# Attention block with forget gates and a top-k indexer: logits of two pairs of heads on four array tiles, values without a transpose of y, new orders on all engines

## The chip, the cores and the metric

One Trainium2 chip, all 8 of its cores, in one launch. Every core computes 64 of the 512 rows of the output and all that these rows need; there is no traffic between cores. The metric is the device time of the slowest core in microseconds, as the median of several executions.

## What is computed

The inputs are x (512 x 1024, float32), a vector c and weights. Shortened, with D the head width of 64:

```python
mod = silu(c) @ w_mod + b_mod;  shift, scale, gate = split(mod, 3)
h = rmsnorm(x, norm_gain) * (1 + scale) + shift
q_a, k_a, v_a, f_logit, g_a, q_b, k_b, v_b, q_i, k_i, w_i, g_b = split(h @ w_in)
# group a, 8 heads: forgetting attention
cum_f = cumsum(log_sigmoid(f_logit + b_forget))
p = softmax(causal(q_a k_a / 8 + cum_f[t] - cum_f[s]));  y_a = (p @ v_a) * silu(g_a)
# group b, 8 heads: each query keeps its 128 best keys by an index score
score = sum_h w_i[h] * relu(q_i[h] k_i);  sel = top_k(causal(score), 128)
p = softmax(q_b k_b / 8 - slope * distance, over sel);  y_b = (p @ v_b) * silu(g_b)
out = rmsnorm(x + gate * (concat(y_a, y_b) @ w_out), final_gain)
```

Keys, values, index keys and forget sums are needed for all 512 positions on every core; queries, gates and the output only for the core's own 64 rows. The own rows are always the last 64 of a shifted copy of x, so that all cores run one program.

## The kernel before

**Precision.** The large projections run as float32r products on split operands: a weight unit w of 128 x 1024 becomes w_hi (a rounding copy, ScalarE, L434) and w_lo = w - w_hi (VectorE L743 or GpSimd L411), and three products hi x hi, hi x lo and lo x hi are added up. h is split in the same way (L471, L750). The small products (index, logits, transposes of probs, values) are plain fp32. In the trace a plain fp32 product shows as two matmul records, a float32r product as one.

**Weights.** 45 units (ORDER, L46) of 512 KB come through a ring of 8 slots together with 8 units of the gate weights (RING, GATE_BEHIND). One queue, SP, issues all loads in the order of the ring; a load waits until the slot's last user is through (s_used, s_gs). w_lo is written over the raw unit in its slot. Four units of the output projection (LATE) go to space of their own when unit k7 has been used.

**Stages.**
1. The head (L753 to L785, L1033 to L1066). c is broadcast to all partitions by TensorE and passed through silu; the 8 chunks of x arrive in 4 pieces of 512 KB; ScalarE squares seven chunks, VectorE one, VectorE and GpSimd add them up, TensorE sums over partitions with a column of ones in two rounds (L1049), VectorE makes variances (L772), GpSimd the power -0.5 (L405), TensorE broadcasts the result (L1060), VectorE scales x with it (L780, L786). keep_warm (L1037) issues products of ones whose result nobody reads.
2. For each of 8 chunks k: VectorE sums of mod_in (L726) give scale and shift, ScalarE and VectorE make h_hi, h_f, h_lo, TensorE adds 24 products (L1085, L1093) into all eight banks: one tile `first` with index keys, index weights and forget logits, and seven of the eight key tiles.
3. Units of queries for the own rows (own_unit, L1115, groups qi, qa, qb, ga, gb, 4 units each; the result has own rows on the partitions and is turned by own_transpose, L1126 and L1131), value tiles (value_tile, L1148: v0 and v1 are the values of group a and b, four units and four tiles of 128 keys each), and the last key tile (key_part, L1165).
4. Between them, each put at a place of TensorE's list by hand (L1266 to L1367): index(j), index_fold, logits(p), transposes(p), values(p), y_transpose(n), out_part. Each engine has such a list, and every instruction waits for the semaphores it needs; an engine does not go past a waiting instruction.
5. out_part(p, i) (L1238), the sum of the two halves, gate, residual and the final norm.

**Two heads at once.** A step p of 0 to 7 is a pair of heads: 2p and 2p+1, group a for p < 4. The 64 own queries of head 2p are laid into rows 0 to 63 and columns 0 to 63 of a block-diagonal 128 x 128 tile bd, those of head 2p+1 into rows and columns 64 to 127 (`blocks`, L534, ScalarE, two copies per group), so that one product with the 128 rows of keys gives the logits of both heads, 128 x 512. A float32r product of the bias with a selector goes ahead of it into the same bank:

```python
t_.matmul(acc[:, :], sel[:, j, :], (bias_f if p < 4 else bias_d)[:, :], start=True, stop=False)
t_.matmul(acc[:, :], bd[:, b, j, :], keys[:, p, :], start=False, stop=True).then_inc(s_l, 1)
```

The index products use bd in the same way with ki (L1178). From the logits: mask_logits(p) adds the mask and takes the smallest value (VectorE, L844; there is one bank for logits, so logits(p) waits for mask_logits(p - 1)); soft(p) is exp with the sum of the row (ScalarE, L543); invert(p) makes 1 / sum (VectorE, L849); transposes(p) turns probs in four blocks (L1202); probs_copy(p) (L550); values(p) has pt stationary and vv moving and adds four products (L1213), which gives queries x (two heads' values), of which only the diagonal blocks are of use; y_scale(p) multiplies by 1 / sum (ScalarE, L568); y_transpose(n) turns batches of 4, 3 and 1 steps (L1222); y_gate (L866), y_hi (L580), y_lo (L874) make the operand of out_part.

**Top-k.** VectorE has 16 rounds of two instructions (L834, L836) over the index scores, spread between its other work; mask_copy and with it mask_logits(4) to (7) wait for their end.

## Time and profile before

| | |
|---|---|
| three timed runs, median (lowest to highest) | 195.09 us (194.24 to 196.05) |
| the profiled execution's own time | 195.16 us |
| its span on the slowest core (7), first to last instruction | 193.0 us |
| spans of the 8 cores | 185.9 to 193.0 us |
| TensorE busy on core 7 | 175.2 us in 812 matmul records |
| VectorE, ScalarE, GpSimd busy | 136.2, 103.2, 61.6 us |
| DMA | 39.22 MB, mean 203 GB/s |

The page shows the slowest core. Busy time counts each matmul record with a modelled end, and such records overlap; a row of the chain of waits gives the time by which the path goes on, which for matmuls is the distance from start to start. Idle time of an engine counts only where the chain passes through it.

### The profile page before, as it was taken

To read this page: it belongs to the slowest core of one execution; us is meant where nothing else is said; L and a number is where in the kernel's file an instruction comes from. 1 tells how busy PE (TensorE), PEld (TensorE's weight loads), DVE (VectorE), ACT (ScalarE), POOL (GpSimd) and SP (SyncE) were. 2 spreads that over 40 slices of the span, in tenths; PEclk is the share of its full clock that TensorE was granted. 3 is DMA by queue.
4 is the path that set the end of the run, shared out by engine and by line. 5 is a ranking of instruction groups with operands and counts; after the bars stand their busy time and mean duration, and the time that the engine had idled before them with its cause. 6 is when DMAs were issued, how large, how long until landed. Compare 5 with 4: busy or idle time off the path is not lost.

```text
span 193.0 us, 2333 instructions; the slowest of 8 cores (185.9 to 193.0 us)
## 1 busy us (share of the span) xinstructions
PE 175.2 (91%) x812; PEld 137.5 (71%) x812; DVE 136.2 (71%) x229; ACT 103.2 (53%) x160; POOL 61.6 (32%) x45
## 2 busy tenths in 40 slices
PE   7968999999999599999993999999999998999961
PEld 5658877888886378876670877887887884779850
DVE  0375588888899892496369969799995334679562
ACT  2632245555315579584644539562414928999530
POOL 7900400000000004064404466079232424375611
PEclk9996699999999969999999999999999999999996
DMA  5999999999974341994099624808090379981001
GB/s 156 204 326 323 319 334 326 341 351 330 322 267 152 115 168 42 262 325 132 20 258 290 214 92 116 322 17 311 0 305 25 109 211 286 363 287 54 0 0 54
DMA packets 9964, 39.22 MB, mean 203 GB/s; under 512 B 1121, under 2 KB 1121, under 8 KB 9058
## 3 DMA queue, kind: packets, MB, share of 16 engines
q1 hardware_dynamic: 9954, 39.09, 63.4%
q8 instruction: 6, 0.10, 0.3%
q14 instruction: 4, 0.03, 0.0%
HBM read 38.82 MB, written 0.26 MB: 203 GB/s over the span
## 4 chain that ended last, share of the span: by engine, by line
PE 50%; DVE 6%; DMA 6%; issue 5%; ACT 4%; POOL 0%; POOLq 0%; ACTq 0%
PE bank L1148 20%; PE bank L1115 6%; DMA raw<-w_units 6%; PE bank L1093 4%; PE bank L1238 4%; PE bank L1213 3%; PE bank L1195 3%; PE bank L1085 3%; PE bank L1165 2%; PE bank L1202 2%; DVE mod_in L726 1%; DVE raw L737 1%; PE bank L1194 1%; PE bank L1131 1%; DVE h_lo L750 1%
## 5 line engine op out<-in xcount | busy, mean ns | idle before, releaser
L411 POOL TENSOR_TENSOR w_lo<-raw,w_hi 128x1024 fp32r<-128x1024 f32 (+1 forms) x18 | 45.2, 2517 | 105.2 <-ACT w_hi L434 105.2
L434 ACT ACTIVATE w_hi<-raw 128x1024 fp32r<-128x1024 f32 x41 | 42.3, 1052 | 17.4 <-DMA raw<-w_units 17.3
L743 DVE TENSOR_TENSOR w_lo<-raw,w_hi 128x1024 fp32r<-128x1024 f32 (+1 forms) x24 | 29.6, 1240 | 5.8 <-ACT w_hi L434 5.7
L1148 PE MATMUL bank<-w_lo,h_hi 128*128 128x512 f32 x64 | 28.4, 444 | 0.9 <-POOL w_lo L411 0.9
L1148 PE MATMUL bank<-w_hi,h_lo 128*128 128x512 f32 x64 | 25.4, 396 | 0.0
L1148 PE MATMUL bank<-w_hi,h_hi 128*128 128x512 f32 x64 | 25.3, 396 | 0.0
L471 ACT ACTIVATE h_hi<-x_all,mod_c 128x512 fp32r<-128x512 f32 (+1 forms) x9 | 6.9, 768 | 27.3 <-DVE mod_c L731 23.5
L726 DVE CUSTOM_DVE_ANT_0 mod_in<-mod_in,c_act,x_all 128x1024 f32<-128x1024 f32 x16 | 20.0, 1281 | 0.0
L1115 PE MATMUL bank<-w_lo,h_hi 128*128 128x512 f32 x40 | 16.8, 419 | 0.0
L1115 PE MATMUL bank<-w_hi,h_hi 128*128 128x512 f32 x40 | 15.8, 396 | 0.0
L1148 PEld LDWEIGHTS bank<-w_lo,h_hi 128*128 128x128 f32 x64 | 12.0, 188 | 5.2 <-POOL w_lo L411 1.3
L1085 PE MATMUL bank<-h_hi,w_hi 128*128 128x512 f32 x56 | 14.5, 400 | 1.0 <-ACT h_hi L471 0.9
L1148 PEld LDWEIGHTS bank<-w_hi,h_lo 128*128 128x128 f32 x64 | 12.1, 189 | 3.8 <-issue 1.4
L1085 PE MATMUL bank<-h_lo,w_hi 128*128 128x512 f32 x56 | 14.3, 397 | 0.0
L1085 PE MATMUL bank<-h_hi,w_lo 128*128 128x512 f32 x56 | 14.2, 395 | 0.0
L1148 PEld LDWEIGHTS bank<-w_hi,h_hi 128*128 128x128 f32 x64 | 12.1, 188 | 2.9
L1085 PEld LDWEIGHTS bank<-h_hi,w_hi 128*128 128x128 f32 x56 | 10.3, 188 | 4.3 <-ACT h_hi L471 2.0
L1037 PE MATMUL bank<-ones 128*128 128x128 f32 x70 | 12.4, 347 | 1.0 <-POOL ones L377 1.0
L1037 PEld LDWEIGHTS bank<-ones 128*128 128x128 f32 x70 | 11.4, 254 | 2.5 <-issue 1.5
L1085 PEld LDWEIGHTS bank<-h_lo,w_hi 128*128 128x128 f32 x56 | 10.4, 188 | 2.7 <-DVE h_lo L750 0.2
L1085 PEld LDWEIGHTS bank<-h_hi,w_lo 128*128 128x128 f32 x56 | 10.5, 188 | 2.6
L737 DVE CUSTOM_DVE_ANT_0 raw<-raw,c_act,x_all 128x1024 f32<-128x1024 f32 x8 | 11.2, 1396 | 0.0
(155 smaller groups left out, 307.1 us busy)
## 6 DMA issues: line engine op xcount, KB each, us to landing
raw<-w_units SPq DMA_DIRECT2D x41, 512.0 KB, 7.1
mod_in<-mod_t SPq DMA_DIRECT2D x7, 1024.0 KB, 15.2
raw<-gate_t SPq DMA_DIRECT2D x8, 512.0 KB, 9.3
raw_late<-w_units SPq DMA_DIRECT2D x4, 512.0 KB, 9.1
x_all<-x_in SPq DMA_DIRECT2D x3, 512.0 KB, 8.4
mod_in<-mod_t SPq DMA_DIRECT2D x2, 512.0 KB, 12.2
x_all<-x_in SPq DMA_DIRECT2D x1, 532.0 KB, 4.4
xo<-x_own SPq DMA_DIRECT2D x1, 256.0 KB, 3.3
```

The source lines that it names most:

```text
L411: g.tensor_tensor(lo_of(w)[:, c], raw_of("w", w)[:, c], hi_of(w)[:, c].bitcast(F32), ALU.subtract)\
L434: a.activation(hi_of(w), raw_of("w", w), ACT.Copy).then_inc(s_whi, 1)
L471: ins = a.activation(h_hi[:, k, t], xt[:, k, t], ACT.Identity, scale=mod_c[:, 2, k:k + 1], bias=mod_c[:, 0, k:k + 1])
L726: v.tensor_tensor_reduce(m, m, c_act[:, :], 0.5, sm[:, b:b + 1], ALU.mult, ALU.add, mod_c[:, which, k:k + 1]).then_inc(s_mm, 1)
L737: v.tensor_tensor_reduce(m, m, c_act[:, :], 0.5, sm[:, S_GATE + n:S_GATE + n + 1], ALU.mult, ALU.add, gate_c[:, n:n + 1]).then_inc(s_gs, 1)
L743: v.tensor_tensor(lo_of(w)[:, c], raw_of("w", w)[:, c], hi_of(w)[:, c].bitcast(F32), ALU.subtract)\
L1037: t_.matmul(bank[b][:, 0:P], ones[:, :], ones[:, :], start=True, stop=True)
L1085: ins = t_.matmul(bank[t][:, :], w[:, t * P:(t + 1) * P], h[:, k, 0:SEQ], start=(k == 0 and n == 0), stop=False)
L1093: ins = t_.matmul(bank[t][:, :], w[:, t * P:(t + 1) * P], h[:, k, 0:SEQ], start=False, stop=(n == 2))
L1115: ins = t_.matmul(bank[pj_bank[n]][:, :], h_hi[:, kk, OWN_AT:SEQ + OWN], src[:, k * SEQ:(k + 1) * SEQ], start=(kk == 0 and i == 0), stop=( ...
L1148: ins = t_.matmul(bank[j][:, :], h[:, kk, j * P:(j + 1) * P], src[:, k * SEQ:(k + 1) * SEQ], start=(kk == 0 and n == 0), stop=(kk == KC - ...
L1238: ins = t_.matmul(bank[b][:, 0:width], y_t[:, p, :], src[:, c0:c0 + width], start=(p == 0 and n == 0), stop=(p == PAIRS - 1 and n == 1))
```

## The change

In parts:

1. **Logits.** logits(m), m = 0 to 3, makes two steps p = 2m and 2m+1 at once, in two banks (5, and 4 for group a or 3 for group b). The queries stand in q_t (128 x 3 x 4 x 64) without zeros around them: rows 0 to 63 hold one head, rows 64 to 127 the other. After two bias products of 128 x 128 come four fp32 products of 64 rows by 64 columns, each on its own quarter of the array. A step p holds heads 4m + half and 4m + half + 2; columns of v, g and f, slopes and rows of w_out are put in this order on the host.
2. **Index.** index(n), n = 0 and 1, issues two products of 64 rows by 128 columns, on the upper and the lower half of the rows.
3. **Values.** values(p) has vv stationary and pt moving, so that y comes out with the values' dimension on the partitions; y_transpose and y_scale are gone. invert(p) now also multiplies probs (128 x 512) by 1 / sum on VectorE, and transposes(p) waits for it. Results of four steps stand beside each other in one bank.
4. **Queries.** `queries(n)` is one copy of 128 x 256 in place of the two of `blocks(n)`.
5. **Head.** All eight squares on ScalarE, seven sums on VectorE (one behind the last square), none on GpSimd; one round of column sums into one bank, one instruction for the variances, one broadcast into one bank. x arrives in 5 pieces (2, 2, 2, 1, 1 chunks), each contiguous in DRAM. The first weight unit comes in two halves and is rounded in two halves, the second after h_hi(0). keep_warm has other counts (10, 4, 3, 5, 2, 7 instead of 20, 3, 6, 3). The mask `tri` is made later, in mask_front.
6. **Orders.** New lists for TensorE, ScalarE and VectorE; units v0_3 and v1_0 come earlier in the ring. The final variance is made ahead of the second gain product.

The core of the diff:

```diff
-        idx_bank = [5, 7, 4, 5]
+        idx_bank = [5, 4, 5, 7]
-        y_bank = [4, 4, 4]
-        turned_bank = [T_BANK, 4, 4, 4, 1]
+        y_bank = [7, 4, 7]
+        PV_BANK_OF = [y_bank[n] for n, r in enumerate(y_batch) for _ in r]
+        turned_bank = [T_BANK, T_BANK, 4, 4, 1]
+        def l_bank(p):
+            return L_BANK if p % 2 == 0 else (4 if p < PAIRS // 2 else 3)
...
# on ScalarE
-            tanh(0)
-            square(0)
-            tanh(1)
-            square(1)
...
-            square(7)
-            split_hi(0)
+            tanh(0)
+            tanh(1)
+            for k in range(KC):
+                square(k)
+            split_hi_first()
...
+                a.activation(h_hi[:, k, 0:SEQ], xt[:, k, :], ACT.Identity, ...).then_inc(s_hhi, 1)
                 if k == 0:
+                    loaded(act, "w", 0)
+                    a.activation(w_hi[:, 0, HALF:D_MODEL], raw[:, 0, HALF:D_MODEL], ACT.Copy).then_inc(s_whi, 1)
+                    a.activation(r_bc[:, :], bank[R_BANK][:, :], ACT.Copy).then_inc(s_rs, 1)
...
+            def queries(n):
+                act.wait_ge(s_qt, n + 1)
+                a.activation(q_t[:, n, :, :], bank[turned_bank[n]][:, 0:4 * OWN].rearrange("p (j i) -> p j i", j=4),
+                             ACT.Copy, scale=Q_SCALE if n else 1.0).then_inc(s_qry, 1)
...
# on VectorE
+            for n, (into, other) in enumerate(((0, 1), (2, 3), (0, 2), (4, 5), (0, 4), (0, 6), (0, 7))):
+                dve.wait_ge(s_sq, (2, 4, 4, 6, 6, 7, 8)[n])
+                if into == 0 and n:
+                    dve.wait_ge(s_acc, n)
+                v.tensor_tensor(sq[:, into, :], sq[:, into, :], sq[:, other, :], ALU.add).then_inc(s_acc, 1)
+            dve.wait_ge(s_ss, 1)
+            v.tensor_scalar(var[:, :], bank[0][:, 0:QT], 1.0 / D_MODEL, EPS, ALU.mult, ALU.add).then_inc(s_var, 1)
...
             def invert(p):
                 dve.wait_ge(s_exp, p + 1)
                 v.reciprocal(p_rec[:, p:p + 1], p_sum[:, p:p + 1]).then_inc(s_rec, 1)
+                dve.wait_ge(s_rec, p + 1)
+                v.tensor_scalar(probs[:, p % 2, :], probs[:, p % 2, :], p_rec[:, p:p + 1], None, ALU.mult).then_inc(s_pn, 1)
...
# VectorE's list, from the second index call on (new)
accumulate(2) forget() group_sum(1) accumulate(3) gate_sum(4) gate_sum(5) mask_logits(0) mask_logits(1)
invert(0) invert(1) score_rows() topk_round(0) topk_round(1) mask_logits(2) topk_round(2) mask_logits(3)
... topk_round(15) selected() invert(3) split_lo(gb3) mask_logits(4) mask_logits(5) invert(4) invert(5)
split_lo(out1) group_sum(3) mask_logits(6) gate_mul(0) mask_logits(7) invert(6) invert(7) group_sum(4)
y_gate(0) y_lo(0) split_lo(out3) gate_mul(1) y_gate(1) y_lo(1) y_gate(2) split_lo(out5) split_lo(out7) y_lo(2)
...
# on TensorE
-            def index(j):
...
-                t_.matmul(bank[idx_bank[j]][:, :], bd[:, 0, j, :], ki[:, :], start=True, stop=True).then_inc(s_is, 1)
+            def index(n):
...
+                for j in (2 * n, 2 * n + 1):
+                    r = slice(j % 2 * HEAD, (j % 2 + 1) * HEAD)
+                    t_.matmul(bank[idx_bank[j]][:, :], q_t[r, 0, 2 * n:2 * n + 2, :], ki[r, :],
+                              start=True, stop=True).then_inc(s_is, 1)
...
+            def logits(m):
...
+                for half in range(2):
+                    p = 2 * m + half
+                    t_.matmul(bank[l_bank(p)][:, :], sel[:, p % 4, :], (bias_f if m < 2 else bias_d)[:, :],
+                              start=True, stop=False)
+                for c in range(2):
+                    for half in range(2):
+                        r = slice(half * HEAD, (half + 1) * HEAD)
+                        ins = t_.matmul(bank[l_bank(2 * m + half)][c * OWN:(c + 1) * OWN, :],
+                                        q_t[r, 1 + m // 2, 2 * (m % 2) + c, :], keys[r, 2 * m + c, :],
+                                        start=False, stop=True)
+                        if c == 1:
+                            ins.then_inc(s_l, 1)
...
-                    ins = t_.matmul(bank[PV_BANK][:, 0:P], pt[:, p % 2, j * P:(j + 1) * P], vv[:, j, p, :],
+                    ins = t_.matmul(bank[b][:, p % 4 * P:(p % 4 + 1) * P], vv[:, j, p, :], pt[:, p % 2, j * P:(j + 1) * P],
...
# TensorE's list around the index, and behind the last key part (new; value_tile is V, own_unit is U)
U(0, 0..3) index_weights() V(0, 0, 2) V(0, 0, 1) own_transpose(0) V(0, 0, 0) V(0, 0, 3) index(0) V(0, 1, 1)
V(0, 1, 2) index(1) V(0, 1, 0) V(0, 1, 3) U(1, 0..3) V(0, 2, 1) V(0, 2, 2) V(0, 2, 0) own_transpose(1)
index_fold() logits(0) V(0, 2, 3) logits(1) transposes(0) ...
key_part(0..3) own_transpose(2) values(0) values(1) transposes(2) U(3, 0..2) logits(2) transposes(3)
values(2) U(3, 3) U(4, 0) logits(3) transposes(4) U(4, 1) values(3) own_transpose(3) U(4, 2) transposes(5)
U(4, 3) values(4) values(5) transposes(6) gate_rows() transposes(7) values(6) own_transpose(4) values(7)
out_pair(0..3)
...
# end
+                if part:
+                    dve.wait_ge(s_ft, 1)
+                    v.tensor_scalar(fin_s[:, 2:3], bank[5][:, 0:1], 1.0 / D_MODEL, EPS, ALU.mult, ALU.add).then_inc(s_fv2, 1)
                 v.tensor_tensor(fin[:, c], fin[:, c], fgain[:, c], ALU.mult).then_inc(s_fg, 1)
```

## Rows read from the trace of the kernel before

**Rows 1.** The page: busy time by engine; granted clock and rate in 40 slices (core 7).

```profile
PE 175.2 (91%) x812; PEld 137.5 (71%) x812; DVE 136.2 (71%) x229; ACT 103.2 (53%) x160; POOL 61.6 (32%) x45
...
PEclk9996699999999969999999999999999999999996
...
GB/s 156 204 326 323 319 334 326 341 351 330 322 267 152 115 168 42 262 325 132 20 258 290 214 92 116 322 17 311 0 305 25 109 211 286 363 287 54 0 0 54
```

**Rows 2.** Cores: span and mean granted clock, of cores 1, 5 and 7.

```profile
core 1: 192.0 us, clock 0.963
...
core 5: 185.9 us, clock 0.983
...
core 7: 193.0 us, clock 0.966
```

**Rows 3.** Stretches of core 1, core 5 and core 7: width, then TensorE busy.

```profile
153.00:163.00 10.00, 8.28 (x43) 6.06 (x41) 3.89 (x5) 4.66 (x8) 2.97 (x2) 1.00 0.84 244
...
107.00:153.00 46.00, 46.00 (x216) 36.53 (x216) 35.45 (x69) 25.60 (x39) 21.72 (x9) 1.00 0.45 157
...
94.00:107.00 13.00, 8.90 (x38) 5.97 (x37) 8.58 (x10) 7.17 (x10) 4.73 (x2) 1.00 0.84 229
```

**Rows 4.** Timeline of TensorE, core 7, at 106 us: start, length, idle before.

```profile
106.15 0.46 PE L1131 MATMUL bank<-ident,qrow 64*128 64x64 f32 x4 [3.23 <-DVE qrow L830]
```

**Rows 5.** Chain of work, core 1, behind 97 us: start, length, what.

```profile
97.57 9.23 DMA raw<-w_units
...
106.82 1.07 ACT w_hi L434
...
107.96 2.38 POOL w_lo L411
```

**Rows 6.** Timeline of the head, core 1.

```profile
14.76 0.63 ACT L438 ACTIVATE sq<-x_all 128x512 f32<-128x512 f32 x1 [1.56 <-DMA x_all<-x_in]
...
15.90 1.05 PE L1049 MATMUL bank<-ones,sq 128*128 128x1 f32 x8 [2.90 <-DVE sq L710]
...
17.70 0.69 DVE L710 TENSOR_TENSOR sq<-sq 128x512 f32<-128x512 f32 x1
...
18.44 1.87 PE L1049 MATMUL bank<-ones,sq 128*128 128x1 f32 x8 [0.30 <-DVE sq L710]
...
20.16 2.91 PE L1037 MATMUL bank<-ones 128*128 128x128 f32 x12
...
20.71 2.40 POOL L405 TENSOR_TENSOR rstd<-var,power 128x2 f32<-128x2 f32 x2 [10.96 <-DVE var L772]
...
22.86 1.60 PE L1060 MATMUL bank<-ident,rstd 128*128 128x128 f32 x8
23.96 0.96 DVE L780 TENSOR_TENSOR x_all<-x_all,bank 128x256 f32<-128x256 f32 x2 [1.88 <-PE bank L1060]
...
26.88 0.69 DVE L750 TENSOR_TENSOR h_lo<-h_f,h_hi 128x512 fp32r<-128x512 f32 x1 [0.82 <-ACT h_f L479]
```

**Rows 7.** Groups by form, TensorE, core 7: count, busy time, mean ns.

```profile
L1195 PE MATMUL bank<-keys,bd 128*128 128x512 f32 x16 | 8.2, 592 | 0.0
```

**Rows 8.** Chain of work, core 7, 163 to 168 us.

```profile
163.18 0.23 PE bank L1194
163.41 0.86 PE bank L1195 x2
164.27 0.39 PE bank L1131 x4
164.66 1.13 PE bank L1115 x4
...
167.32 0.44 PE bank L1222 x4
```

**Rows 9.** Groups by form, VectorE, core 7.

```profile
L1028 DVE TENSOR_SCALAR fin<-fin,fin_s 128x512 f32<-128x512 f32 x1 | 0.5, 489 | 0.7 <-POOL fin_s L422 0.7
```

**Rows 10.** Timeline of the end, core 7.

```profile
188.76 0.43 DVE L1023 TENSOR_TENSOR fin<-fin,fgain 128x256 f32<-128x256 f32 x1 [0.31 <-ACT fin_junk L701]
```

More of the change, by code:

```diff
@@ L329, in _ @@
             sp.dma_start(c_row[:, :], c_in).then_inc(s_c, 16)
-            for i in range(KC // 2):
-                c = slice(0 if i == 0 else N_SMALL + 2 * i * SEQ, N_SMALL + 2 * (i + 1) * SEQ)
-                sp.dma_start(x_all[:, c], x_in[:, c]).then_inc(s_x[i], 16)
+            for i, chunks in enumerate(X_PIECES):
+                c = slice(0 if i == 0 else N_SMALL + chunks.start * SEQ, N_SMALL + chunks.stop * SEQ)
+                sp.dma_start(x_all[:, c], x_in[P * c.start:P * c.stop].rearrange("(p w) -> p w", p=P)).then_inc(s_x[i], 16)
             def load_unit(e):
@@ L705, in _ @@
             v = nc.vector
-            def add_squares(into, other, squares):
-                dve.wait_ge(s_sq, squares)
-                v.tensor_tensor(sq[:, into, :], sq[:, into, :], sq[:, other, :], ALU.add).then_inc(s_acc, 1)
             def silu(half):
@@ L993, in _ @@
             y_gate(2)
+            split_lo(W_NO["out", 5])
+            split_lo(W_NO["out", 7])
             y_lo(2)
-            split_lo(W_NO["out", 7])
             def fold(n):
@@ L1386, with by_pair @@
     q_a, k_a, v_a, f_g, g_a, q_b, k_b, v_b, q_i, k_i, w_i, g_b = (w[:, at[n]:at[n + 1]] for n in range(12))
+    heads = np.array([4 * m + half + 2 * c for m in range(2) for half in range(2) for c in range(2)])
+    def by_pair(m):
+        return m.reshape(-1, N_FOX, HEAD)[:, heads].reshape(-1, N_FOX * HEAD)
+    v_a, v_b, g_a, g_b = (by_pair(m) for m in (v_a, v_b, g_a, g_b))
+    w_out = w_out.reshape(2, N_FOX, HEAD, D_MODEL)[:, heads].reshape(-1, D_MODEL)
     first = np.zeros((D_MODEL, P), w.dtype)
```

479 lines of the change are left out of this document (208 added, 271 removed).

## The prediction, made before the changed kernel ran

> **What bounds the kernel now.** I read the page first. TensorE is busy for 175.2 of 193.0 us and no other engine for more than 136.2 [rows 1]; what is left is idle time of TensorE in a few places and the work itself. The next view is the one by cores, because the metric is the slowest of eight: the spans run from 185.9 us (core 5) to 193.0 us (core 7) with the same instructions [rows 2]. The table by stretches says where they part. Core 5 has TensorE busy without a gap: 46.00 of 46 us between 107 and 153. Core 7 loses 4.1 us between 94 and 107. Core 1 loses 1.7 us between 153 and 163 [rows 3]. The chain of core 1 names the cause: TensorE frees a slot of the ring of weights, the load into it lands 9.23 us later, ScalarE takes 1.07 us for the high part, GpSimd 2.38 us for the low part, and only then TensorE goes on [rows 5]. The rest of core 1's distance from core 5 arose before 30 us, in the head. I make the sum on core 1 (192.0 us), not on core 7: 3.2 us of core 7's gap are a queue on VectorE (the forget chain ahead of group_sum(1)) [rows 4], which the new order dissolves, while core 1's late head stays in every stage. What lies around the span is 195.16 - 193.0 = 2.16 us, and the profiled time is within 0.1 us of the median of the runs shown, 195.09.
>
> **The head.** On core 1 the last piece of x is there at 14.76 us. Its square (0.63) is followed by two rounds of sums, with VectorE's own square and a mod_sum between, and the last sum starts only at 17.70; eight records of column sums take 1.87 us, the variances follow at 20.3, GpSimd's powers take 2.40, twelve warming records 2.91, the broadcast starts at 22.86, and VectorE scales x at 23.96 [rows 6]. After the change one product is left behind the last square: 14.76 + 0.63 + 0.69 = 16.1 us. The eight records of column sums cost 1.05 us where the granted clock is full and 1.87 us where it is half, both in [rows 6] (the half clock is the two slices of 6 tenths on the page, [rows 1]), so the variances are there at 17.3 to 18.1 and both powers at 19.7 to 20.6. TensorE runs ten warming records (2.91 / 12 = 0.24 each at the low clock, 2.4 in all), then the eight records of the broadcast (1.60) with four warming records between: 1.6 us at the full clock, about 2.6 at the half. VectorE's scaling then starts at 20.3 (full clock throughout) to 23.0 (half throughout). Behind it the new order is longer than the old: half of a w_hi, 0.53 [rows 5], now stands on ScalarE between h_hi and h_f, so 3.5 us instead of 26.88 - 23.96 = 2.9. h_low(0), from which VectorE's pace of the chunks runs, starts at 23.8 to 26.5 instead of 26.88: a gain of 3.1 to 0.4 us. TensorE has fewer warming products than before while it waits for x, so I expect the low clock for the sums and the full one for the broadcast, about 22.0 + 3.5 = 25.5: minus 1.4. That each piece of x now lies in one stretch of memory has no row; in the slice where x lands the page has 204 GB/s, in the next 326 [rows 1], so the 1.3 MB behind the first piece could gain 2.4 us at most, or lose 0.5 by shorter rows; I stay at the slice in which x lands and take 0.2. **Minus 1.6 us.** The split first weight unit and the smaller last pieces of x hide in this; what they cost in the queue is two more issues of some 0.5 us each on SP, ahead of loads that land ten microseconds later.
>
> **Logits and index products.** An fp32 product with 512 columns is two records, 592 ns each as modelled but 0.43 us apart: 0.86 us in the chain. Sixteen such records make the eight logits, eight the four index products; a bias product is one record of 0.23 us [rows 7, 8]. So before: 8 x (0.23 + 0.86) = 8.7 us and 4 x 0.86 = 3.4 us. After: two bias products and four tile products for two pairs, and two products on row tiles per call of index. The records of one tile must follow each other, since they are the two parts of one product; what no row shows is how far different tiles run beside each other. Three prices for a group of four:
> - all beside each other: 0.86 us; logits 4 x (0.46 + 0.86) = 5.3, index 2 x 0.86 = 1.7: minus 5.1 us together;
> - the records start in program order, so that the first of a tile runs beside the second of the tile before: 5 x 0.43 = 2.15; logits 4 x 2.61 = 10.4, index 2 x 3 x 0.43 = 2.6: plus 0.9 us;
> - one after the other: 8 x 0.43 = 3.44; logits 4 x 3.90 = 15.6, index 3.4: plus 6.9 us.
>
> The records issued for this form are in the order a, b of tile one, a, b of tile two, and every row of the trace has TensorE in program order, so I take the middle: **plus 0.9**. Each group also leaves the form of 128 rows and comes back. The nearest row is the transpose from 64 rows: behind its 0.39 us the next four records of own_unit take 1.13 us, where four of 0.23 make 0.93 [rows 8], so 0.2 us on the way back, and with something on the way in 0.3 a group (0 to 0.4). Six groups: **plus 1.8** (0 to 2.4).
>
> The Trainium skill ("TensorEngine Tiling (Array Packing)", Key Properties) says that tiles take weights and products in parallel and that changing the tiling mode drains the engine. By the first half of that alone the group of four costs 0.86 us and this step is worth 6 us more than I take; the drain agrees with the 0.2 us behind the 64-row transpose. The skill's "TensorE: Matmul & The Clock Gate" (Part 3, The mechanism) has products start and end strictly in program order, which speaks against the change in the order in which it issues its tiles: by it the group costs 2.15 us, more than the two block-diagonal products of 1.72 us that it replaces. No row of before can decide between them.
>
> **y untransposed.** The eight transposes of y (0.44 us for four [rows 8], 0.9 us) go: **minus 0.9**. values() swaps its operands, both 128 x 128, and costs the same 0.89 us. ScalarE loses eight scalings of the values, for which the next values() waits; VectorE gains eight scalings of probs. The nearest row for one is 489 ns, the final 128 x 512 product with a column [rows 9]: 3.9 us, and they lie between exp and transposes(p). For p up to 3 tiles of v1 cover them; for p = 4 to 7 they are in the chain mask, exp, invert, transposes, copy, values.
>
> **Orders.** Unit v0_2 is freed by value_tile(0, 0, 3), which moves ahead of index(0): from the release to the first use TensorE then has four value tiles (six records, 1.4 us, each), four own_unit (four records, 0.93) and both index calls (1.6 with the forms), 12.5 us, instead of three tiles, two own_unit and three index products, 8.7 us; the load needs 9.23 + 1.07 + 2.38 = 12.7 us at worst [rows 5]. forget() and group_sum(1) come ahead of accumulate(3), relu(3) ahead of forget_soft: core 7's 3 us of waiting for group_sum(1) go. Of core 1's idle I let the 1.7 us of [rows 3] go and 0.3 us of smaller gaps. Against it stands the end: y_gate(0) and y_lo(0) now run after group_sum(4), just ahead of out_pair(0), and split_lo of out5 and the half of out7 stand on VectorE between y_gate(2) and y_lo(2), some 2 us with out_part(7, 0) behind them; TensorE has 5.1 us of out products to cover this. I charge 0.4. Together **minus 1.6** (0 to minus 2.4). Moving the final variance ahead of a gain product of 0.43 us [rows 10] saves 0.1, since the sum it needs comes only just before that product ends.
>
> **Sum.** -1.6 + 0.9 + 1.8 - 0.9 - 1.6 - 0.1 = -1.5; 192.0 - 1.5 + 2.16 = **192.7 us**. Head (-3.1 to -0.4), forms (0 to 2.4) and idle (-2.4 to 0) together could reach 188.6 to 196.1; as they hardly all fall on one side, its own range is 190 to 195.5.
>
> **Rivals.**
> - Full overlap of the tiles: 6.0 us less than the forecast, 186.7. With TensorE that much faster, ring and last chain (exp, invert, copy) come into sight; if 1.5 us is lost there, 188.2 us. For it speaks that tiles share neither rows with one neighbour nor partitions of a bank; against it that each product is two records. Chance 0.27.
> - No overlap: the logits are where it decides. The group takes 3.44 us and the kernel has 6.0 us more TensorE work than forecast, without a cover: 192.7 + 6.0 = 198.7 us. It turns slower than before as soon as a group of four costs over about 2.7 us. Nothing in the rows excludes it; chance 0.13.
> - The last chain binds. From logits(2) on TensorE waits for mask, exp and invert on two engines, and out_part for y_lo behind two split_lo. Four waits of 0.7 us: 195.5 us. The 0.9 us that scaling adds to a pair of pairs speaks for it; TensorE's 7.5 us of own_unit products between speak against. Chance 0.12.
> - The head gives nothing, because the low clock lasts into the broadcast and the first chunk: 194.3 us. Chance 0.08. The forecast has 0.40.
>
> About 1% (2 us) is what a measurement of this kernel can tell from no change. Faster by more (below 193.1): all of full overlap and over half of the forecast, 0.54. Slower by more (above 197.0): no overlap and a little of the chain, 0.14. Within: 0.32. The range that leaves out 2 in 10 is 187.2 to 197.5 us.
>
> **What would show it.** Starts of the records of one logits group: 0.43 us from tile to tile means program order, a few ns full overlap, 0.86 none. Variances on the slow cores near 18 us instead of 20.3; no gap of TensorE at 102 to 106 us on core 7; next to no transposes of 128 x 128 behind the last exp but those of probs. The forecast is wrong if the groups cost under 1.3 or over 2.7 us, or if TensorE idles over 2 us between the last group and the last out product.

## The result, and the profile of the changed kernel

The changed kernel takes **187.3 us** (median of four runs; 186.8 in the profiled one) where the kernel before takes 195.0. The ratio is 0.9576, 95% interval 0.9491 to 0.9661; a second series beside other experiments gave 0.9555 (0.9519 to 0.9592). So the change is worth 8.3 to 8.6 us by these ratios where the forecast was 2.3. Some executions find a few cores at a lower granted clock and take some per cent longer: ratios and means of cores leave them out, and of the series with e12, e13 and e14, where cores 6 and 7 had 0.87 to 0.92 in every execution, only stretches of the cores that kept their clock are used.

Cores of the changed kernel, span and mean granted clock (before: 185.9 to 193.0 [rows 2]):

```profile
core 0: 177.4 us, clock 0.993
core 1: 184.7 us, clock 0.977
...
core 5: 182.8 us, clock 0.976
```

In these two executions the fastest and the slowest core both moved by 8.3 to 8.5 us, and the distance between them stayed 7 us.

Page of the slowest core (core 1): busy time by engine, granted clock and rate in 40 slices.

```profile
PE 170.4 (92%) x810; PEld 135.0 (73%) x810; DVE 136.4 (74%) x234; ACT 100.1 (54%) x149; POOL 57.1 (31%) x43
...
PEclk9999999999999978999999999999999999999995
...
GB/s 103 252 318 288 336 350 332 351 335 330 349 345 171 131 227 0 112 410 277 2 118 409 275 220 66 120 269 408 165 117 114 96 311 279 362 95 0 0 0 57
```

TensorE is busy for 4.8 us less than in [rows 1] with two records fewer.

Chain of work, core 1, 77 to 139 us: start, length, line, records. L1115 are value tiles, L1147 index products, L1167 bias products, L1172 the groups of four tile products, L1183 transposes of probs.

```profile
81.82 2.82 PE bank L1115 x12
84.64 1.06 PE bank L1147 x4
85.70 2.96 PE bank L1115 x12
...
101.77 0.67 PE bank L1167 x2
102.44 1.02 PE bank L1172 x8
103.46 1.58 PE bank L1115 x6
105.04 0.56 PE bank L1167 x2
105.61 1.02 PE bank L1172 x8
106.62 0.59 PE bank L1183 x4
107.21 1.38 PE bank L1115 x6
...
123.57 14.96 PE bank L1115 x66
```

A group of four takes 1.02 us for eight records, two products with 128 rows took 2 x 0.86 = 1.72 [rows 8]. The starts of its records (core 1) are 102.366, 102.373, 102.381 and 102.386 us for the first records of the four tiles and 102.846, 102.853, 102.860 and 102.866 for the second ones. The seventh and the eighth record raise the semaphore, as the program has it for the third and the fourth product; so the last four records are the second parts, in the order of the program. The records of a product do not follow each other directly: all four first parts start some 7 ns apart, and 0.48 us later all second parts. Behind a group the same six value records take 1.58 in place of 1.38 us, the transposes 0.59 in place of 0.44: 0.15 to 0.2 us on the way back. The last row is a surprise: 66 value records in 14.96 us are 227 ns each. In the kernel before they start 234 ns apart, on every core, as in this row of its chain (core 1, value tiles):

```profile
130.16 8.42 PE bank L1148 x36
```

Timeline of the head, core 1: last squares, column sums, powers, normalised x (before: 23.96), low part of chunk 0 (before: 26.88, [rows 6]).

```profile
10.47 2.19 ACT L450 ACTIVATE sq<-x_all 128x512 f32<-128x512 f32 x4 [0.90 <-DMA x_all<-x_in]
...
14.82 1.83 PE L1013 MATMUL bank<-ones,sq 128*128 128x1 f32 x8
...
17.01 2.84 POOL L413 TENSOR_TENSOR rstd<-var,power 128x2 f32<-128x2 f32 x2 [9.54 <-DVE var L731]
...
21.75 0.69 DVE L736 TENSOR_TENSOR x_all<-x_all,bank 128x512 f32<-128x512 f32 x1 [2.25 <-PE bank L1021]
...
25.10 0.69 DVE L720 TENSOR_TENSOR h_lo<-h_f,h_hi 128x512 fp32r<-128x512 f32 x1
```

The head gave 1.8 us here. The last square ends at 12.66 us; before it was 14.76 + 0.63 = 15.39. Four sums on VectorE, the first begun at 11.65, last until 14.73, the eight column sums run at half the clock, GpSimd's powers take 2.84 us, not 2.40 [rows 6]. The cores differ: chunk 0 starts at 20.4 us on three of them and at 21.5 to 23.7 on the others.

What holds core 1 back later is a new wait. Chain of work behind 145 us:

```profile
145.33 11.66 DMA raw_late<-w_units
...
166.63 0.63 PE bank L1183 x4
...
169.63 6.62 PE bank L1215 x40
```

ScalarE, core 1, at that place: start, length, idle before.

```profile
153.30 0.71 ACT L534 ACTIVATE probs<-probs,l_min 128x512 f32<-128x512 f32 x1
153.91 0.19 ACT L534 ACTIVATION_READ_ACCUMULATOR probs<-probs,l_min 128x1 f32 x1
155.72 1.06 ACT L442 ACTIVATE w_hi_late<-raw_late 128x1024 fp32r<-128x1024 f32 x1 [1.62 <-DMA raw_late<-w_units]
157.01 1.06 ACT L442 ACTIVATE w_hi_late<-raw_late 128x1024 fp32r<-128x1024 f32 x1 [0.23 <-DMA raw_late<-w_units]
158.09 0.59 ACT L521 ACTIVATE qrow<-bank 64x512 f32<-64x512 f32 x1
```

ScalarE waits here for units that out_pair needs ten microseconds later. The copy behind them, group_copy(3) at 158.09, is what TensorE waits for now: between 145 and 170 us TensorE is busy for 22.90 us on core 1 and for 25.00 of 25 on cores 0, 3 and 4.

A measure free of the head helps from here on: the **TensorE stretch**, from the first record of own_unit(0) to the start of the last record of the out products. Where TensorE never waits it is 106.2 us before (cores 0 and 5; the others 106.4 to 111.7) and 100.6 after (cores 0, 3, 4; the others 101.3 to 103.8). The shortest stretch of a kernel is taken as TensorE's work, and what a core has over it as waiting.

The stretch does not tell the whole of what sets the cores apart. Of the 7.3 us between cores 0 and 1 after the change, 2.4 are waits in the stretch, 0.2 lie behind it and 4.6 are there before own_unit(0): chunk 0 starts 3.2 us later on core 1, and the last chunk costs more. Chain of work, the 24 products of chunk 7, on core 0 and on core 1:

```profile
63.67 5.74 PE bank L1058 x24
...
66.69 7.36 PE bank L1058 x24
```

On every core TensorE has just waited 2.4 us for h_lo(7). At the end of this wait the granted clock falls to half for 3.4 us on cores 1, 3 and 6 and stays full on the other five; in the kernel before it fell there on all eight, and the 24 products took 7.2 to 7.4 us. So the mean start of own_unit(0) over the cores moved from 74.1 to 71.2 us, by more than the 1.8 us of core 1. What decides on which cores the clock falls was not tested.

### The profile page after: what moved, and what is told of

Read it like the earlier page. It is cut to its first block, busy times and chain, and to the rows that moved or that the text cites. A ratio compares the mean times of both kernels' runs of the same rounds, so it can differ in the third digit from the quotient of the medians.

```text
span 184.7 us, 2306 instructions; the slowest of 8 cores (177.4 to 184.7 us)
## 1 busy us (share of the span) xinstructions
PE 170.4 (92%) x810; PEld 135.0 (73%) x810; DVE 136.4 (74%) x234; ACT 100.1 (54%) x149; POOL 57.1 (31%) x43
## 4 chain that ended last, share of the span: by engine, by line
PE 47%; DMA 6%; ACT 4%; DVE 4%; issue 3%; SPq 1%; POOL 0%; POOLq 0%; ACTq 0%
PE bank L1115 24%; DMA raw_late<-w_units 6%; PE bank L1082 6%; PE bank L1058 4%; PE bank L1215 4%; PE bank L1132 3%; ACT w_hi L442 2%; DVE mod_in L696 1%; PE bank L1147 1%; PE bank L1172 1%; PE bank L1197 1%; PE bank L1183 1%; DVE h_lo L720 1%; PE bank L1167 1%; DVE raw L707 1%
## 5 line engine op out<-in xcount | busy, mean ns | idle before, releaser
L419 POOL TENSOR_TENSOR w_lo<-raw,w_hi 128x1024 fp32r<-128x1024 f32 (+1 forms) x18 | 42.2, 2359 | 94.1 <-ACT w_hi L442 94.1
L442 ACT ACTIVATE w_hi<-raw 128x1024 fp32r<-128x1024 f32 x40 | 41.5, 1053 | 14.7 <-DMA raw<-w_units 14.7
L1115 PE MATMUL bank<-w_lo,h_hi 128*128 128x512 f32 x64 | 25.7, 402 | 0.0
L1115 PE MATMUL bank<-w_hi,h_hi 128*128 128x512 f32 x64 | 25.0, 391 | 0.0
L1115 PE MATMUL bank<-w_hi,h_lo 128*128 128x512 f32 x64 | 24.9, 389 | 0.0
L469 ACT ACTIVATE h_hi<-x_all,mod_c 128x512 fp32r<-128x512 f32 x8 | 6.5, 815 | 27.4 <-DVE mod_c L701 23.5
L998 PE MATMUL bank<-ones 128*128 128x128 f32 x68 | 15.5, 412 | 1.7 <-POOL ones L388 1.0
L998 PEld LDWEIGHTS bank<-ones 128*128 128x128 f32 x68 | 14.3, 316 | 3.5 <-issue 1.5
L1082 PE MATMUL bank<-w_lo,h_hi 128*128 128x512 f32 x40 | 16.1, 401 | 0.0
L1082 PE MATMUL bank<-w_hi,h_hi 128*128 128x512 f32 x40 | 15.6, 390 | 0.0
L1115 PEld LDWEIGHTS bank<-w_lo,h_hi 128*128 128x128 f32 x64 | 12.0, 188 | 4.6 <-issue 1.6
L1115 PEld LDWEIGHTS bank<-w_hi,h_hi 128*128 128x128 f32 x64 | 12.0, 188 | 2.6
L1115 PEld LDWEIGHTS bank<-w_hi,h_lo 128*128 128x128 f32 x64 | 12.0, 188 | 2.3
L792 DVE MAX8 top<-score 64x8 f32<-64x512 f32 x16 | 10.9, 684 | 0.4
```

The costliest lines, as they stand in the source:

```text
L419: g.tensor_tensor(lo_of(w)[:, c], raw_of("w", w)[:, c], hi_of(w)[:, c].bitcast(F32), ALU.subtract)\
L442: a.activation(hi_of(w), raw_of("w", w), ACT.Copy).then_inc(s_whi, 1)
L469: a.activation(h_hi[:, k, 0:SEQ], xt[:, k, :], ACT.Identity, scale=mod_c[:, 2, k:k + 1], bias=mod_c[:, 0, k:k + 1]).then_inc(s_hhi, 1)
L792: v.max(top8[:, :], score[:, :]).then_inc(s_tk, 1)
L998: t_.matmul(bank[b][:, 0:P], ones[:, :], ones[:, :], start=True, stop=True)
L1082: ins = t_.matmul(bank[pj_bank[n]][:, :], h_hi[:, kk, OWN_AT:SEQ + OWN], src[:, k * SEQ:(k + 1) * SEQ], start=(kk == 0 and i == 0), stop=( ...
```

## The experiments

Each is compared with the kernel before on its own chip, and the ratio is the figure to compare: the changed kernel itself has 184.8 and 182.4 us for its slowest core on two chips. "Fastest" and "slowest" are the spans of the fastest and slowest of eight cores, as means over n executions. The shortest stretch is that of one profiled execution.

| kernel | median us | ratio, 95% | fastest | slowest | n | shortest stretch |
|---|---|---|---|---|---|---|
| changed | 187.3 | 0.9576 (0.949-0.966) | 177.7 | 184.8 | 3 | 100.6 |
| changed again (c1) | 184.9 | 0.9555 (0.952-0.959) | 177.5 | 182.4 | 4 | 100.6 |
| e1 | 186.4 | 0.9592 (0.954-0.965) | 179.7 | 184.7 | 6 | 102.3 |
| e2 | 194.9 | 0.9973 (0.992-1.002) | 183.7 | 192.0 | 8 | 104.8 |
| e3 | 186.1 | 0.9547 (0.948-0.961) | 179.4 | 183.8 | 5 | 102.6 |
| e4 | 187.4 | 0.9613 (0.956-0.967) | 179.2 | 185.3 | 6 | 100.6 |
| e5 | 184.2 | 0.9434 (0.930-0.957) | 177.4 | 181.9 | 4 | 100.6 |
| e6 | 189.6 | 0.9734 (0.953-0.994) | 183.3 | 187.6 | 2 | 105.3 |
| e7 | 185.0 | 0.9475 (0.933-0.962) | 178.7 | 182.7 | 4 | 101.9 |
| e16 (e7 again) | 186.0 | 0.9598 (0.956-0.964) | 178.9 | 183.5 | 6 | 101.9 |
| e8 | 186.0 | 0.9444 (0.917-0.972) | 177.7 | 182.1 | 2 | 100.6 |
| e9 | 187.2 | 0.9667 (0.957-0.976) | 180.1 | 184.2 | 5 | 103.2 |
| e10 | 185.8 | 0.9655 (0.956-0.975) | 177.9 | 184.0 | 4 | 100.6 |
| e11 | 186.5 | 0.9707 (0.959-0.982) | 179.3 | 184.6 | 4 | 102.2 |
| e15 (e12 again) | 184.4 | 0.9518 (0.948-0.956) | 177.6 | 181.7 | 3 | 100.8 |
| e17 (e14 again) | 185.5 | 0.9589 (0.956-0.962) | 177.6 | 183.1 | 4 | 100.7 |

e12, e13 and e14 took 191.5, 193.5 and 191.7 us, and the kernel before 196.6 on their chip.

**Operand places** (e1, e2, e13).

```
-N_SMALL = 64
+N_SMALL = 40        # e1; e13: 48; e2: the kernel before with 64
```

> The changed kernel with N_SMALL 40 in place of 64: all that lies behind the small columns in SBUF (x and keys, the ring of weights, w_hi, c_act) moves by 96 bytes back to where the kernel before had it. Theory A (the place of the operands sets TensorE's pace): records of 512 columns start 234 ns apart as in the kernel before, not 228; some 520 such records, so 2 to 3 us more than the changed kernel, 189 to 190.5 us. Theory B (the pace comes from something else, the chip or the other edits): 228 ns and 187.3 us within 0.7.

> The kernel before with N_SMALL 64 in place of 40 and nothing else. Theory A: records of 512 columns 228 ns apart in place of 234, 2 to 3 us less than the kernel before: 192 to 193 us. Theory B: 234 ns and 195.1 us within 0.7.

> The changed kernel with N_SMALL 48: the weights and keys start 64 bytes below where the changed kernel has them (at a multiple of 64 bytes, but not of 128), between the 40 of e1 (a multiple of 32 only, 234 ns from record to record) and 64 (a multiple of 128, 228 ns). If 64 bytes are what counts, 228 ns; if 128 bytes are, 234 ns.

Chain of e1, core 1: own_unit(1) and the value tiles.

```profile
88.56 3.75 PE bank L1082 x16
...
120.16 15.46 PE bank L1115 x66
```

Chain of e13, core 1: own_unit(1), ahead of where its clock fell.

```profile
89.68 3.73 PE bank L1082 x16
```

Sixteen records take 3.63 us in the changed kernel, 3.75 in e1 and 3.73 in e13; 66 take 14.96 and 15.46. Theory A holds for the pace, in both directions (e2: 227 to 229 ns). h lies where it lay, so it is the weights that count. In the value and own products, where they are the moving operand, only the place at a multiple of 128 bytes gives 227 ns. In the chunks, where they are the stationary one, e13 has 229 to 230 ns and e1 232, so 64 bytes are nearly enough there. The stretch shows it as 1.7 us (e1) and 1.4 (e2, 106.2 to 104.8 on one core; the others of e2 wait, 106.6 to 114.1). From chunk 0 to own_unit(0) hardly anything changes: 48.9 us in e1 for 48.8 on the fastest cores, and 49.8 to 50.0 in e2 for 50.0 on all cores but one. So the pace counts for some 300 records and not for the 520 that the expectation had. The fastest core of e1 is 2.0 us later, but the median time shows it hardly: both intervals hold no effect as well. The expectation was right for the pace and missed the time.

**Tile products** (e3, e10). e3 computes each pair's logits as before; e10 only changes the order of the four tiles.

```
-                for c in range(2):                       # e3
-                    for half in range(2):
-                        ins = t_.matmul(bank[l_bank(2 * m + half)][c * OWN:(c + 1) * OWN, :], q_t[r, ...], keys[r, ...])
+                for half in range(2):
+                    t_.matmul(bank[l_bank(p)][:, :], bd[:, m // 2, p % 4, :], keys[:, p, :], ...)
```

> The changed kernel with the logits of each pair computed again by one product of 128 rows with a block-diagonal operand, two such products in a row in place of four tile products; orders, index products on row tiles and everything else stay. If the tiles of a group really run beside each other and that is worth what the records say (a group 1.02 us against 1.72 us for two whole products, some 0.2 us of it given back behind the group), four groups make 2 to 3 us: 189.3 to 190.3. If the change of form costs as much as the overlap saves, the same time as the changed kernel, 187.3 within 0.7. ScalarE has two more copies, 0.3 us each, off the path.

> The changed kernel with the four tile products of a group of logits in another order: both column halves of the upper 64 rows, then both of the lower 64. If the tiles really go beside each other in any order, a group still takes 1.02 us in the chain with the four first records some 7 ns apart and the four second ones 0.48 us later; time as the changed kernel, 186.8 within 1. If only neighbours on other rows go together, the group takes 2.0 us or more and the fastest core 4 x 1 us longer, 181 to 182 in place of 177.7.

Chain of e3, core 3:

```profile
98.13 1.72 PE bank L1180 x4
99.85 1.39 PE bank L1124 x6
```

Chain of e10, core 3:

```profile
97.74 1.02 PE bank L1172 x8
98.76 1.59 PE bank L1115 x6
```

The stretch of e3 is 2.0 us longer: four groups at 0.70 less the 0.2 of the return would be 2.0. So the overlap is real and the change of form cheap. The fastest core is 1.8 us later too (179.4), but the ratio of e3 is that of the changed kernel. e10: the order in which the program names the tiles does not matter, on the same 64 rows or on others. Its first records start 6 to 7 ns apart again, the second ones 0.48 us later, and now the sixth and the eighth record raise the semaphore, as the new order has it.

**Head** (e4): the head's parts as in the kernel before.

> The changed kernel with the head of the kernel before: four pieces of x as rows of one matrix, the sums of squares split over VectorE and GpSimd, the first weight unit in one load, the old warming records. If the head gives what the chain of core 1 shows (h_low(0) 1.6 to 1.8 us earlier), 189 us. If the ring of loads behind it takes the gain away, 187.3 within 0.7. Forecast of the record: 1.6 us.

The fastest core is 1.5 us later and the ratio 0.4 to 0.6% above the two series of the changed kernel, 0.7 to 1.1 us: the forecast's 1.6 us at the fastest core, though the intervals of the ratios overlap. Chunk 0 starts at 22.2 to 26.8 us in place of 20.4 to 23.7. The mean over the cores is 24.3 us in place of 22.1, and the clock falls in chunk 7 on all eight cores again; so own_unit(0) starts at 74.3 us in the mean in place of 71.2. On the mean core the head was worth 3 us there.

**Loads** (e5): half the bytes of 37 weight units.

```
+                if kind == "w" and n >= KC:
+                    sp.dma_start(raw[:, e % RAW, 0:HALF], src[:, 0:HALF]).then_inc(s_raw[e % RAW], 16)
+                    return
```

> The changed kernel with half the bytes of every weight unit behind the eight first ones (0.25 MB in place of 0.5 MB). Left out: the second half of each of these units; the high parts are copied from the first half twice and the low parts made from the high parts, with the same instructions, sizes and order on every engine. The fastest core is not held up by loads, so it stays at 177.7 us of span. Theory C (loads that land late make up the distance of the slowest core from the fastest, together with the late head of some cores): the slowest core falls from 184.8 to some 182, time 184; all of the rest of the distance (4 us) is there before TensorE's first own_unit, as spread of the heads. Rival D (loads are never what the slowest core waits for): 186.8 us as it is.

TensorE busy between 145 and 170 us in e5, cores 1 and 4 (width, then TensorE):

```profile
145.00:170.00 25.00, 25.00 (x168) 20.20 (x168) 14.84 (x35) 17.57 (x31) 8.71 (x5) 1.00 0.26 71
...
145.00:170.00 25.00, 24.80 (x164) 19.89 (x163) 15.76 (x34) 18.70 (x32) 8.72 (x5) 1.00 0.33 108
```

e5 leaves out half of each of these units, so it does not compute the output; its instructions keep their sizes and their order. All eight stretches are now 100.6 to 100.9 us. This shows that the waiting behind own_unit(0) is waiting for loads. The fastest core gains nothing. The ratio is 1.2 to 1.4% below those of the changed kernel, 2.4 to 2.8 us, with an interval that allows 0.

**Orders** (e6, e11, e14/e17).

> The changed kernel with its head, its operand places (N_SMALL 40), its logits and its index products as in the kernel before; what stays of the change are the new orders and pair of banks, y untransposed with the scaling of probs on VectorE, and the final variance. Sum of the single undos on the fastest core (2.0 places, 1.8 logits, 1.6 head, some 0.9 index): 177.7 + 6.3 = 184.0 us of span there, about that of the kernel before (184.8). Theory E (the orders take the stalls from the late cores): the slowest core stays well under the 192.5 of the kernel before, 187 to 189, time 189 to 191. Rival F (the parts simply add up on every core): slowest 191, time 193.

Cores of e6: slowest and fastest.

```profile
core 4: 182.5 us, clock 0.991
core 5: 187.0 us, clock 0.969
```

The new orders and the untransposed y alone make 2.7% of the time (0.6 to 4.7), about 5 us. The stretch says how: 105.3 to 105.5 us on seven cores and 106.3 on the eighth, where before it was 106.2 to 111.7. The shortest fell by 0.9 us, what the y transposes cost; the rest are the waits of the late cores, up to 5.5 us of them. That is theory E.

```
-            forget()                                    # e11, VectorE
-            group_sum(1)
             accumulate(3)
             gate_sum(4)
+            forget()
+            group_sum(1)
```

> The changed kernel with VectorE's forget() and group_sum(1) behind accumulate(3) and gate_sum(4) again, and relu(3) behind forget_soft on ScalarE, as in the kernel before. If this queue alone is what cost the late cores of the kernel before up to 4.4 us ahead of the first logits, TensorE waits for group_sum(1) again ahead of them: 1 to 3 us more on most cores, time 188 to 190. If the other moves (three own value tiles behind the release of the ring slot of v0 2, products of own_unit(1) unbroken) are what took the waits away, 186.8 within 1 and the first logits at the same distance from own_unit(1) as in the changed kernel (9.2 us).

Timeline of TensorE in e11, core 1: own_transpose(1) and the wait ahead of it.

```profile
97.22 0.46 PE L1098 MATMUL bank<-ident,qrow 64*128 64x64 f32 x4 [1.49 <-DVE qrow L788]
```

On ScalarE relu(3) goes behind forget_soft again too. This queue costs 1.5 us on every core (fastest 179.3), the same wait that core 7 showed at 3.23 [rows 4]. The ratio is 1.3 to 1.5% above those of the changed kernel, the most of the single undos.

```
             value_tile(0, 0, 0)                        # e14, e17
-            value_tile(0, 0, 3)
             index(0)
             value_tile(0, 1, 1)
             value_tile(0, 1, 2)
+            value_tile(0, 0, 3)
```

> The changed kernel with value_tile(0, 0, 3), the last one that reads the unit v0 0, behind the first index products and two tiles of v0 1 again, as in the kernel before: the slot of the ring comes free 3.8 us later, TensorE's work is the same. Theory C (loads that land late hold the slow cores, and the order sets how much time they have): the fastest core stays at 177.7, or up to 1 us over it, some cores wait ahead of the first logits (own_unit(1) to logits(0) 10 to 12 us in place of 9.2), slowest up by 1 to 2, time 187.5 to 188.5. Rival: the load has time enough even so; all as the changed kernel, 186.8 within 1.

> The kernel of e14_slot_freed_late. On the cores that kept their clock 9.45 to 11.0 us lay between the first record of own_unit(1) and the first bias product, 9.19 on all of e12 beside it, so loads did come late there. Theory C: the slowest core 1 to 2 us above the control's, time 187.5 to 188.5; rival: waiting there is only waited for sooner than later, time within 1 of the control.

Timeline of TensorE in e17, core 2: a value tile that waits for its unit's low part.

```profile
92.27 0.50 PE L1115 MATMUL bank<-w_lo,h_hi 128*128 128x512 f32 x1 [0.65 <-POOL w_lo L419]
```

From own_unit(1) to logits(0) e17 needs 9.2 to 10.8 us where the control needs 9.2 on all cores. So on some cores the release decides whether that load is late, but the ratio rises by 0.3% only (0.9589 against 0.9555, the intervals overlap), under the 1 to 2 us of theory C. The stretches are 100.7 to 103.1 us, as in the control (100.6 to 102.7), so the waits here do not add up with those at the end.

**Copies behind late loads** (e7/e16, e9, e12/e15): ScalarE's order behind soft(5).

```
             soft(5)                                     # e12, e15
+            group_copy(3)
             split_hi(38)
             split_hi(39)
-            group_copy(3)
+            probs_copy(4)
             split_hi(40)
-            probs_copy(4)
             split_hi(41)
```

> The changed kernel with another order on ScalarE behind soft(5): group_copy(3), probs_copy(4), soft(6), probs_copy(5) and so on each come ahead of one more split_hi of the late weight units, and VectorE's low part of out 1 comes behind mask_logits(6). On the core whose late units landed after 11.7 us TensorE waited some 2 us for copies that stood behind them. Theory C: the fastest core as it was (177.7), the slowest 1 to 2 us lower, time 185 to 186. Rival: the splits only get later and the out products wait for them instead: 187 or more, fastest core too.

> The copies ahead of the late splits as in e7_copies_first, but each split in the earliest gap of ScalarE: out 1 and 2 right behind group_copy(3), out 3 behind probs_copy(4), out 6 behind probs_copy(6), and out 7 ahead of y_hi(1) again. In e7 the last low part (y_lo(2)) ended at 168.3 in place of 167.3 us and the out products took 8.85 us in place of 7.55 on every core. If that is all that e7 lost, the out products take 7.55 again, the fastest core is back at 177.7, the slowest at 181.5 to 182.5, time 183.8 to 184.6. If the splits of out 1 and 2 still hold probs_copy(4) where the late units land after 11 us, the slowest stays at 184 to 185 and the time at 186 to 187.

> The changed kernel with only group_copy(3) moved ahead of the splits of out 1 and out 2 on ScalarE, probs_copy(4) ahead of those of out 3 and 4, and group_sum(3) ahead of the low part of out 1 on VectorE. In e9 three of VectorE's instructions that touch SBUF alone ran beside GpSimd's low parts and took 2.54, 2.30 and 1.89 us where they take 1.22, 1.22 and 0.43 alone, and the out products waited. If that is what e9 lost, here, where GpSimd's low part of out 6 starts before 158.5 us as in the changed kernel, the out products take 7.6 us on the fastest core again, which stays at 177.7 to 178.3, the slowest at 182 to 183.5, time 184.3 to 185.6. Rival: the order of the splits counts by itself: fastest 179 or more, time 186.5 or more.

> The changed kernel itself, as the control for the three beside it: 186.8 us within 1, fastest core 177.7 of span, slowest 184.8.

> The kernel of e12_group_copy_first, on a chip whose two dies hopefully run alike. On the cores that kept their clock the out products took 7.54 us again, but the stretch from the fourth pair's logits to the first out product lasted 17.8 to 18.7 us, in place of 17.6 on undelayed cores and up to 20.8 on delayed ones of the changed kernel. So fastest core 177.9, slowest 182 to 183.5, time 184.3 to 185.6 against 186.8 of the control; if the late splits then only hold the out products, no difference to the control.

> The kernel of e7_copies_first beside its control: fastest core 178.7, slowest 182.7, time 185 in place of 186.8. If its lead came from the chip, 186.8 within 1.

e7 took the waits between 145 us and the out products away, which shows the cause named above: all eight stretches of e16 are 101.9 to 102.1 us, and what is left between its cores is there before own_unit(0), at 69.2 to 75.2 us. But the out products need 8.85 us in place of 7.55; beside its control (e16) it is no better. e9 is worse still. The reason is in VectorE's and GpSimd's timelines of e9, core 2:

```profile
152.47 2.54 DVE L713 TENSOR_TENSOR w_lo_late<-raw_late,w_hi_late 128x1024 fp32r<-128x1024 f32 x1
161.17 1.89 DVE L834 TENSOR_TENSOR y_t<-y_f,y_t 128x256 fp32r<-128x256 f32 x1 [0.90 <-ACT y_t L564]
162.99 2.30 DVE L713 TENSOR_TENSOR w_lo_late<-raw_late,w_hi_late 128x1024 fp32r<-128x1024 f32 x1
```

```profile
151.54 2.38 POOL L419 TENSOR_TENSOR w_lo_late<-raw_late,w_hi_late 128x1024 fp32r<-128x1024 f32 x1 [3.12 <-ACT w_hi_late L442]
...
160.43 3.78 POOL L419 TENSOR_TENSOR w_lo<-raw,w_hi 128x1024 fp32r<-128x1024 f32 x2 [2.66 <-ACT w_hi L442]
```

and in the changed kernel, core 0, where the two do not meet:

```profile
149.96 1.23 DVE L713 TENSOR_TENSOR w_lo_late<-raw_late,w_hi_late 128x1024 fp32r<-128x1024 f32 x1
...
161.16 0.43 DVE L834 TENSOR_TENSOR y_t<-y_f,y_t 128x256 fp32r<-128x256 f32 x1 [0.88 <-ACT y_t L564]
```

Each of the three began while a GpSimd subtraction ran, and ended 1.09, 0.27 and 1.08 us behind the end of that one (153.92, and 162.8 and 164.2 for the two of the last row). That is 0.15 us less than its own length (1.23, 0.43), as if it could only start then. The changed kernel has one such meeting too, at another place: on core 0 a low part of VectorE begun at 109.35 us, within a GpSimd subtraction that ends at 109.85, takes 1.58 us. In e12, on the cores that kept their clock, the out products took 7.54 us again. e15 moves the two copies, and group_sum(3) on VectorE, and its out products take 7.54 us as well: stretch 100.8, slowest core 181.7 against 182.4, ratio 0.9518 against 0.9555 of the control on the same chip. That it is better, by 0.7 us, is not shown: the intervals (0.948 to 0.956, 0.952 to 0.959) overlap.

**Warming** (e8: keep_warm(16) for keep_warm(10)).

> The changed kernel with sixteen warming products in place of ten behind the two of c. On the cores whose head was slow TensorE stood idle between 10.5 us and the square of the sixth chunk, and its records ran at half the clock until 22 us; the first product of chunk 0 came at 23.6 us in place of 20.4. If the idle stretch is what holds the clock down, most cores start chunk 0 at 20.4: the median core 1 to 2 us lower, and the slowest 1 to 3 us if loads let it. If the clock goes by something else, nothing changes beyond 0.5 us.

Chunk 0 starts at 20.5 to 23.8 us, its mean over the cores 22.1 as in the changed kernel. On cores 0 and 5 TensorE now runs without a gap and at the full clock from 10 to 13 us, and the broadcast behind 17.9 us still goes at half (258 ns from record to record). So that idle stretch is not what costs the head its clock. What does is open: cores 0 and 5 stand idle for 1.29 us ahead of the column sums, but core 1, which waits 0.94 us ahead of the broadcast and nowhere else there, as core 4 does, loses the clock at 17.0 us, and core 4 keeps it.

## Why the prediction was wrong

The forecast was 192.7 us; the kernel takes 187.3, and 186.8 in the profiled execution, on which the terms are measured. By its own terms:

- **Head, -1.6.** Right as a sum: 1.8 on core 1 (h_low(0) at 25.10, forecast 25.5), 1.5 by e4. That it came out is luck, as its parts were wrong and cancel: x gave 2.7 us (forecast 0.2); the sums behind the last square took 2.1 us (12.66 to 14.73) where one product of 0.69 was forecast; and the broadcast, put at the full clock, ran at half on core 1 as the column sums did, behind powers that took 0.4 us more. It also left out the clock in chunk 7, which core 1 lost before and after.
- **Logits and index, +0.9, and forms, +1.8.** The failing step is "I take the middle": that the records start in program order, a and b of one tile before a of the next. A group costs 1.02 us, not 2.15, and the form 0.15 to 0.2 us, not 0.3. Together the logits gave 2.0 us (e3) and the index products 1.0 (2 x (1.72 - 1.06), less 0.15 for each return): -3.0 where the forecast had +2.7. These 5.7 us are nearly all of the 5.9 by which the forecast was off; the other errors cancel. The rule of the Trainium skill's "TensorEngine Tiling (Array Packing)" (Key Properties) that tiles work in parallel was the one to go by. The prediction set against it the rule of the Trainium skill's "TensorE: Matmul & The Clock Gate" (Part 3, The mechanism) that products start and end strictly in program order, and drew too much from it: that a tile has to wait for both parts of the product ahead of it, though the same section has products on different tiles overlap. The trace agrees with the rule itself, as the four products start in program order, 7 ns apart, and their last records do too. What the prediction missed is that order does not hold back the next tile: the second part of the first product starts behind the first part of the fourth.
- **The pace of TensorE.** No term at all: 7 ns a record, 1.7 us of the stretch (e1). N_SMALL was changed from 40 to 64, and I read it as a size of x, not as the place of everything behind it.
- **y transposes, -0.9.** Right (e6 against before: 106.2 to 105.3).
- **Stalls and orders, -1.6.** Right in mechanism, too small. I let 2.0 us of core 1's idle time go; its stretch was 3.0 us over the shortest, and core 7's 5.5. In e6 all but one are within 0.2 us of the shortest. Against it stands a new wait for the late units, 2.4 us on core 1, that I had placed on VectorE (0.4) and not on ScalarE. The net on core 1 is 3.0 - 2.4 = 0.6.
- **Final variance, -0.1.** Nothing: from the start of the last copy of the out products to the final scaling 3.82 us on core 5 before, 3.95 on core 0 after.

The sum on core 1 by what was measured: head -1.8, TensorE's work 100.6 - 106.2 = -5.6 (y 0.9, pace 1.7, logits 2.0, index 1.0), waits -0.6, and behind the last record of the out products +0.7 (7.1 to 7.7 us, the last power and the store among it); -7.3, as 192.0 to 184.7 shows. The index has no run of its own; its 1.0 is also what is left of e6's 105.3 us down to 100.6 behind pace and logits. The full-overlap rival (186.7) met the number. Its tiles with the forms make -3.3, near the -3.0 measured; that its total fits as well is partly luck, since the pace, which it lacks too, stands in for the new wait and the longer end.

What the single undos do not settle: e1 and e3 lengthen TensorE's stretch by 1.7 and 2.0 us and the fastest core by 2.0 and 1.8, but the time by 0.4% and -0.1% against c1, with intervals of 0.5 and 0.6% to each side. All four undone parts together (e6: places, logits, index and head) show as 3.1 to 3.5 us of time for 4.7 us of stretch and 1.5 of head, and as 5.7 us on the fastest core. That a late load swallows part of what TensorE loses would fit, since a core that works longer gives its loads more time. But the waits do not show it clearly: 0 to 1.6 us in e3 and 0 to 2.8 in e1, against 0 to 3.2 and 0 to 2.1 (c1) in the changed kernel. How much of each undo the loads swallow stays open.

## What to carry to other kernels

Find TensorE's work as the shortest stretch over the cores, and the waits as what each core has over it; a term that belongs to the one shows on every core, a term of the other only on the slowest, and a change has to be priced on both. Small products that use a quarter of the array paid here when put on four tiles at once, in any order. A constant that moves the buffers behind it is an edit to every instruction that reads them.

## What the runs showed of the hardware

- Two-record fp32 products on four tiles of 64 rows and columns: first records 7 ns apart, second ones 0.48 us later, 1.02 us in all; on two row tiles 1.06 us.
- Records of 512 columns start 227 ns apart with the weights at a multiple of 128 bytes in SBUF. With the weights as the moving operand they start 234 ns apart at a multiple of 64 (e13) or 32 (e1), as the stationary one 229 to 230 and 232 ns.
- VectorE's instructions on SBUF that begin while a GpSimd subtraction runs: 2.54 and 2.30 for 1.23 us, 1.89 for 0.43 (e9).
- At the end of a wait of 2.4 us TensorE's granted clock fell to half on eight of eight cores before and on three of eight after; the next 24 records then took 7.0 to 7.4 us in place of 5.6 to 5.7.
